# Index items inside projection blocks, c rows between the halves of x, and a four-bank start of the MLP

## What was changed

Five things are moved. The index items of a block, which followed it, are issued inside it: in a `features_chunk` one behind each product group kk = 1 to 6, in a `tokens_chunk` one behind token block 0, one behind 1 and two behind 2; ScalarE takes them one slot earlier. The first rows on c stand between the two pairs of x row blocks, ahead of which only the first block of x is turned before the small rows. The first root is spread before the last rows and the sums. In the second norm the last square is not added to the others but summed by TensorE on its own. The first MLP unit runs four slices of h across all four banks, then the other four bank by bank; its step stands outside the loop.

```diff
--- before.py
+++ after.py
@@ -558,7 +558,7 @@
                 if Q_IQ + 4 <= q < Q_LOOP:
                     j = q - Q_IQ - 4
                     take_iq(IQ_ORDER[4 + j], 4 + j, pj[:, j, :], q)
-                for n in items_at(q):
+                for n in items_at(q + 1):
                     index_relu(n)
                 if Q_LOOP <= q < Q_WO:
                     g, r = divmod(q - Q_LOOP, PER_GQ)
@@ -590,9 +590,12 @@
 
             act.dma_start(rows[0:96, 0, :], b_ada).then_inc(rows_landed, 16)
             act.dma_start(rows[0:V_ROWS, 1, :], vecs).then_inc(rows_landed, 16)
-            act.wait_ge(rows_taken, 2)
-            act.activation(csilu[:, 1, :], vec[:, V_C:V_C + KT], ACT.Exp, scale=-1.0).then_inc(silu_exp, 1)
             for tb in range(NB):
+                if tb == 1:
+                    act.wait_ge(rows_taken, 2)
+                    act.activation(csilu[:, 1, :], vec[:, V_C:V_C + KT], ACT.Exp, scale=-1.0).then_inc(silu_exp, 1)
+                if tb == 2:
+                    take_first(0, 0)
                 act.wait_ge(x_landed[tb % 2], 16 * (tb // 2 + 1))
                 need(act, x_squared, tb)
                 act.activation(x_junk[:], x_nat[:, tb % 2, :], ACT.Square,
@@ -603,8 +606,7 @@
                                    pj[:, q, :].rearrange("p (k t) -> p k t", k=4), ACT.Copy).then_inc(x_taken, 1)
             for cc in range(4):
                 if cc == 0:
-                    for sec in range(2):
-                        take_first(0, sec)
+                    take_first(0, 1)
                 for j in range(4):
                     if cc > 0 and j % 2 == 0:
                         take_first(cc, j // 2)
@@ -778,14 +780,13 @@
                 if cc == 0:
                     dve.wait_ge(x_squared, NB)
                     dve.tensor_scalar(ms[:, 0:NB], ms[:, 0:NB], 1.0 / D, EPS, ALU.mult, ALU.add).then_inc(ms_ready, 1)
-                take_first_mods(cc)
-                dve.wait_ge(mod_taken, 2 * cc + 2)
-                fold(4 * cc, 0, KT, V_N1, 4)
-                if cc == 0:
                     spread(ms, diag1, 1)
                     dve.wait_ge(rstd_spread, 1)
                     own.link(dve.tensor_copy(rstd1[:], pa[:, 2, :]))
                     dve.wait_ge(x_taken, 16)
+                take_first_mods(cc)
+                dve.wait_ge(mod_taken, 2 * cc + 2)
+                fold(4 * cc, 0, KT, V_N1, 4)
                 for m in range(5):
                     kt = 4 * cc + m
                     if m < 4:
@@ -1028,12 +1029,14 @@
                     dve.wait_ge(added, v + 1)
                     if t == 0:
                         own.link(dve.tensor_tensor(ss[:], resid[:, t, :], resid[:, t, :], ALU.mult))
-                    else:
+                    elif t < KT - 1:
                         own.link(dve.tensor_tensor(sq[:, 0, :], resid[:, t, :], resid[:, t, :], ALU.mult))
-                        if t < KT - 1:
+                        if t < KT - 2:
                             own.link(dve.tensor_tensor(ss[:], ss[:], sq[:, 0, :], ALU.add))
                         else:
                             dve.tensor_tensor(ss[:], ss[:], sq[:, 0, :], ALU.add).then_inc(ss_ready, 1)
+                    else:
+                        dve.tensor_tensor(sq[:, 1, :], resid[:, t, :], resid[:, t, :], ALU.mult).then_inc(ss_ready, 1)
 
             def ret_state(k):
                 dve.wait_ge(state_done, k + 1)
@@ -1143,7 +1146,7 @@
             def turn(dst, src):
                 return pe.transpose(dst, src, ident)
 
-            def tokens_chunk(u, j, k0, is_first, is_last, freed, count):
+            def tokens_chunk(u, j, k0, is_first, is_last, freed, count, items=()):
 
                 pe.wait_ge(lo_done, 4 * u + j + 1)
                 for tb in range(NB):
@@ -1157,9 +1160,12 @@
                                        is_first and j == 0 and kk == 0, is_last and j == 3 and kk == 1)
                     if is_last and j == 3 and tb < 3:
                         last.then_inc(proj_done, 1)
-                last.then_inc(chunk_used, 1)
-
-            def features_chunk(q, src, k0, bank, start, stop, ready=None, count=0, trip=0):
+                    if tb == NB - 1:
+                        last.then_inc(chunk_used, 1)
+                    for n in items[slice(*((0, 1), (1, 2), (2, 4), (4, 4))[tb])]:
+                        index_item(n)
+
+            def features_chunk(q, src, k0, bank, start, stop, ready=None, count=0, trip=0, items=()):
 
                 j = q % 4
                 pe.wait_ge(lo_done, q + 1 + 32 * trip)
@@ -1168,21 +1174,23 @@
                         pe.wait_ge(ready, count + kk + 1)
                     last = product(bank, [w[:, j, P * kk:P * kk + P] for w in (w_hi, w_lo)],
                                    [src[:, k0 + kk, s, :] for s in (HI, LO)], start and kk == 0, stop and kk == 7)
-                last.then_inc(chunk_used, 1)
+                    if kk == 7:
+                        last.then_inc(chunk_used, 1)
+                    for n in items[kk - 1:kk] if kk else ():
+                        index_item(n)
 
 
             pe.wait_ge(const_landed, 16)
-            pe.wait_ge(rows_landed, 32)
-            pe.transpose(pa[:, 0, 0:96], rows[0:96, 0, :], con[0:96, C_ID:C_ID + 96]).then_inc(rows_turned, 1)
-            pe.transpose(pa[:, 1, 0:V_ROWS], rows[0:V_ROWS, 1, :],
-                         con[0:V_ROWS, C_ID:C_ID + V_ROWS]).then_inc(rows_turned, 1)
-            for tb in range(NB):
+
+            def turn_x(tb):
+
                 pe.wait_ge(x_landed[tb % 2], 16 * (tb // 2 + 1))
                 for q in range(4):
                     need(pe, x_taken, 4 * tb + q - 3)
                     for m in range(4):
                         last = turn(pj[:, q, P * m:P * m + P], x_nat[:, tb % 2, P * (4 * q + m):P * (4 * q + m + 1)])
                     last.then_inc(x_turned, 1)
+
             def spread(diag, count):
 
                 pe.wait_ge(diag_ready, count)
@@ -1240,18 +1248,30 @@
                                    [h[:, kt, s, :] for s in (HI, LO)], kt == 0, kt == KT - 1)
                 last.then_inc(chunk_used, 1)
 
-            for cc in range(5):
+            turn_x(0)
+            pe.wait_ge(rows_landed, 32)
+            pe.transpose(pa[:, 0, 0:96], rows[0:96, 0, :], con[0:96, C_ID:C_ID + 96]).then_inc(rows_turned, 1)
+            pe.transpose(pa[:, 1, 0:V_ROWS], rows[0:V_ROWS, 1, :],
+                         con[0:V_ROWS, C_ID:C_ID + V_ROWS]).then_inc(rows_turned, 1)
+            turn_x(1)
+            for t in range(4):
+                first_rows(0, t)
+            turn_x(2)
+            turn_x(3)
+            for t in range(4, 7):
+                first_rows(0, t)
+            spread(diag1, NB)
+            first_rows(0, 7)
+            sum_first(0)
+            pe.wait_ge(x_taken, 16)
+            for cc in range(1, 5):
                 for s in range(4):
                     if cc < 4:
                         for t in ((0, 1, 2, 3), (4, 5), (6, 7), ())[s]:
                             first_rows(cc, t)
                         if s == 3:
                             sum_first(cc)
-                    if cc > 0:
-                        early_chunk(4 * (cc - 1) + s)
-                if cc == 0:
-                    spread(diag1, NB)
-                    pe.wait_ge(x_taken, 16)
+                    early_chunk(4 * (cc - 1) + s)
 
             for j in range(4):
                 pe.wait_ge(lo_done, Q_SMALL + j + 1)
@@ -1323,14 +1343,12 @@
                 hf, j = divmod(q - Q_IQ, 4)
                 if hf == 0:
                     pe.wait_ge(proj_free, 4 + j + 1)
-                features_chunk(q, h, 8 * hf, pj[:, j, :], hf == 0, hf == 1)
+                features_chunk(q, h, 8 * hf, pj[:, j, :], hf == 0, hf == 1, items=items_at(q))
                 if q == Q_IQ + 2:
                     pe.wait_ge(ik_ready, 8)
                     for tb in range(NB):
                         last = turn(pa[:, 0, P * tb:P * tb + P], ik2[:, tb].rearrange("p a b -> p (a b)"))
                     last.then_inc(ik_turned, 1)
-                for n in items_at(q):
-                    index_item(n)
                 for n in ada_pieces_at(q):
                     ada_group(n)
                 for n in ada_sum_at(q):
@@ -1387,9 +1405,7 @@
                     freed, count = (v_taken, 4 * g - 4) if g else (iq_ready, 4)
                 else:
                     freed, count = proj_free, 8 + 16 * g + 4 * (group - 1)
-                tokens_chunk(q // 4, q % 4, 8 * hf, hf == 0, hf == 1, freed, count)
-                for n in items_at(q):
-                    index_item(n)
+                tokens_chunk(q // 4, q % 4, 8 * hf, hf == 0, hf == 1, freed, count, items_at(q))
                 if r == Q_TURN_AT:
                     q_transposes(g)
                 if r in TURNS_AT:
@@ -1470,9 +1486,12 @@
                     ret_back(7)
 
 
-            pe.wait_ge(ss_ready, 1)
-            for tb in range(NB):
```

(30 more changed lines are left out.)

## What the kernel has to compute

```python
mod = silu(c) @ w_ada + b_ada                      # six sections of 2048
h = rms_norm(x, norm1_g) * (1 + scale1) + shift1
rq, rk, rv, rg, dq, dk, dv, iq, ik, iw = split(h @ w_in)
y_ret = silu(rg) * layer_norm(retention(rotate(rq), rotate(rk), rv)) * ret_beta
# index score: 16 heads of 64; the best 128 keys of each query are kept
score = einsum('bqhs,bqh->bqs', relu(einsum('bqhd,bsd->bqhs', iq, rms_norm(ik))), iw)
y_dsa = attention(dq, dk, dv, top_k(score, 128)) * dsa_beta
x = x + gate1 * (concat(y_ret, y_dsa) @ w_out)
h = rms_norm(x, norm2_g) * (1 + scale2) + shift2
return x + gate2 * (square(relu(h @ w_mlp1)) @ w_mlp2)   # w_mlp1: 2048 x 8192
```

## Where the time went without the edit

| what | before |
|---|---|
| time, median of 3 runs | 2603.3 us (2598.88 to 2604.12) |
| the profiled execution: its own time | 2593.34 us |
| the profiled execution: its span | 2591.5 us |
| TensorE matmul busy (PE) | 2470.3 us, 95% of the span |
| TensorE weight load busy (PEld) | 1950.5 us, 75% |
| VectorE, ScalarE, GpSimd busy | 803.0, 624.1, 964.3 us |
| the chain that ended last | PE 91%, DVE 4%, issue 2%, DMA 2%, ACT 1% |
| mean granted TensorE clock | 0.976 of full speed |

### One profiled run, no edit

How to read it: one execution, slowest core, us unless ns; L and a number is a source line. 1 busy time by engine, 2 the same in 40 slices (tenths; PEclk the granted TensorE clock), 3 DMA queues, 4 the chain that set the end, 5 groups by cost and what they waited for, 6 DMA issues and landing times.

```text
span 2591.5 us, 27939 instructions
## 1 busy us (share of the span) xinstructions
PE 2470.3 (95%) x11430; PEld 1950.5 (75%) x11430; DVE 803.0 (31%) x1239; ACT 624.1 (24%) x822; POOL 964.3 (37%) x414
## 2 busy tenths in 40 slices
PE   4999778999999989999999999999999999999999
PEld 2686456777767778777888888888888888888887
DVE  2222347531213347675211203112112122131221
ACT  3222221222112222213212213222122122221222
POOL 1233113323433223343444444444444444444442
PEclk7999889999999999999999999999999999999999
DMA  8953225546564464122232232232332322322331
GB/s 328 358 194 130 98 98 192 194 163 215 195 217 157 166 215 133 66 96 82 88 94 95 92 97 97 98 98 98 98 98 98 98 98 98 98 98 98 98 112 51
DMA packets 183701, 343.00 MB, mean 132 GB/s; under 512 B 4337, under 2 KB 31124, under 8 KB 182804
## 3 DMA queue, kind: packets, MB, share of 16 engines
q1 hardware_dynamic: 174944, 336.77, 38.1%
q10 hardware_dynamic: 8628, 4.28, 0.6%
HBM read 324.26 MB, written 16.78 MB: 132 GB/s over the span
## 4 chain that ended last, share of the span: by engine, by line
PE 91%; DVE 4%; issue 2%; DMA 2%; ACT 1%; SPq 0%; POOL 0%; ACTq 0%; DVEq 0%
PE pj L1140 53%; PE pa L1140 29%; PE pa L1202 4%; PE pa L1144 1%; DVE sq L1116 1%; PE pa L1355 1%; DMA resid<-xT_dram 1%; PE pa L1317 1%; PE pa L1377 1%; PE pa L1196 0%; PE pj L1144 0%; DMA rows<-vecs 0%; DVE junk L810 0%; DMA ada_first<-w_ada_in 0%; SPq L386 0%
## 5 line engine op out<-in xcount | busy, mean ns | idle before, releaser
L681 POOL TENSOR_TENSOR w_lo<-raw,w_hi 128x1024 fp32r<-128x1024 f32 (+1 forms) x396 | 945.8, 2389 | 1558.5 <-ACT w_hi L477 1558.5
L477 ACT ACTIVATE w_hi<-raw 128x1024 fp32r<-128x1024 f32 (+1 forms) x396 | 416.8, 1054 | 1750.4 <-PE pj L1140 1181.4
L1140 PE MATMUL pj<-h,w_hi 128*128 128x512 f32 x1664 | 524.5, 397 | 8.9 <-DVE h L774 4.6
L1140 PE MATMUL pj<-w_hi,h 128*128 128x512 f32 (+1 forms) x1536 | 494.5, 395 | 3.0 <-DVE rot L920 3.0
L1140 PEld LDWEIGHTS pj<-w_hi,h 128*128 128x128 f32 x1536 | 290.8, 193 | 121.4 <-issue 57.0
L1140 PEld LDWEIGHTS pj<-h,w_hi 128*128 128x128 f32 x1664 | 315.0, 191 | 84.0 <-issue 14.1
L1140 PE MATMUL pa<-h,w_hi 128*128 128x512 f32 x1152 | 357.3, 392 | 0.0
L1140 PE MATMUL pj<-h,w_lo 128*128 128x512 f32 x832 | 327.4, 394 | 0.0
L1140 PE MATMUL pj<-mid,w_hi 128*128 128x512 f32 x1024 | 317.7, 391 | 5.6 <-DVE mid L1120 5.6
L1116 DVE TENSOR_TENSOR sq<-relu 128x512 f32<-128x512 f32 x64 | 160.5, 2507 | 519.5 <-ACT relu L637 519.5
L1140 PE MATMUL pa<-mid,w_hi 128*128 128x512 f32 x1024 | 316.1, 390 | 0.0
(11 more groups left out here) (159 smaller groups left out, 1577.8 us busy)
## 6 DMA issues: line engine op xcount, KB each, us to landing
raw<-w_mlp_in SPq DMA_DIRECT2D x64, 2048.0 KB, 8.7
ada_rows<-w_ada_in SPq DMA_DIRECT2D x64, 1024.0 KB, 5.0
raw<-w_in_in SPq DMA_DIRECT2D x22, 2048.0 KB, 8.1
ada_first<-w_ada_in SPq DMA_DIRECT2D x32, 1024.0 KB, 9.1
raw<-w_out_in SPq DMA_DIRECT2D x8, 2048.0 KB, 8.3
ret<-ret_dram SPq DMA_DIRECT2D x32, 256.0 KB, 4.1
raw<-w_in_in SPq DMA_DIRECT2D x4, 1792.0 KB, 13.9
x_nat<-x_in SPq DMA_DIRECT2D x4, 1024.0 KB, 7.5
```

Of the source, the lines that this page charges most:

```text
L477: act.activation(split_chunk(w_hi, u, j), raw_chunk(u, j), ACT.Copy).then_inc(hi_done, 1)
L681: pool.tensor_tensor(split_chunk(w_lo, u, j), raw_chunk(u, j), split_chunk(w_hi, u, j).bitcast(F32), ALU.subtract).then_inc(lo_done, 1)
L1140: last = pe.matmul(dst, lhs[a], rhs[b], start=start and n == 0, stop=stop and n == 2)
```

## Forecast, written ahead of the run

TensorE was taken to set the end almost everywhere, through its idle time and clock, with transfers setting the pace at the start. Index 45, start 7 and second norm 7 us sum to 59 us, from 2603.3 to 2544 us, range 2526 to 2566.

## On the chip

The kernel now needs 1.4% less time.

| | before | changed |
|---|---|---|
| time, median of 4 runs each | 2602.27 us (2598.88 to 2604.12) | 2565.03 us (2563.05 to 2567.05) |
| ratio to before | 1 | 0.9858, 95% interval 0.9841 to 0.9875 |
| the profiled execution: its own time | 2593.34 us | 2567.05 us |
| the profiled execution: its span | 2591.5 us | 2565.2 us |
| TensorE matmul busy | 2470.3 us, 95% | 2487.0 us, 97% |

The kernel is 37.2 us faster, which is 1.4%. The forecast was 2.3%, and its chance of 0.96 stood on "faster"; where changes under 2% count as the same, this one does. The profiled execution of before is itself 8.9 us under the median of its kernel, so the two traces differ by 26.3 us only. Inside a trace, stretches are compared by the work that is in both kernels.

What follows compares the result with a forecast made beforehand.

Steps and rivals of the forecast that it cites:

- Index items: Stretch from 230 to 375 us: index work under projection products returns idle time and clock, 45 us after a reserve.
- the 8 us "for what remains of the wait behind the last item and for 48 switches": Index stretch: reserve held back from the gain for remaining waiting and for switches between item and projection, 8 us.
- the 53 us that the prediction had before it kept 8 us back: Index stretch, at best: 37.4 us of TensorE idle time plus about 15.6 us of clock.
- The way to a slower kernel that the prediction feared: Index stretch: single items stall TensorE over 1.5 us each for bank or weight, 72 us, 2616 us; slower 0.02.
- Start: Kernel start: using raw rows earlier fills the transfer hole at 20 to 40 us; later transfers limit it to 7 us.
- The earlier root: Kernel start: the spread root no longer stands between sums and h; part of the start's 7 us.
- Second norm: TensorE's waits for ss (4.37 us) and h (2.47 us) shrink through the skipped addition and four banks, 7 us in all.
- 3.5 and about 5 us less a loss at the weights: Second norm: skipped addition 3.5 us, four banks about 5 us, but next unit's w_hi waits behind sixteen slices; 7 us.

## Review

### Why the prediction stayed within its range and missed two terms

Forecast: 2544 us, range 2526 to 2566, faster. Measured: 2565.0 us, 37.2 us faster in place of 59. That is inside the range by 1 us, and one of the four executions, at 2567.05 us, lay outside: the total held by luck as much as by its terms. The main cause of the gain is the index stretch: with the items inside the blocks and nothing else changed the kernel took 2565.4 us against 2601.3, 35.9 us less.

- **Index items, forecast 45 us, measured 33.2 us by the traces and 35.9 us alone.** The mechanism was right: with the items issued inside the blocks, what ScalarE and VectorE do with them runs under large products. The idle time behind the bursts (26.0 us ahead of the groups on c, 7.0 us ahead of their sums) went to zero, and the granted clock of the stretch rose from 0.85 to 1.00.

  The term that failed is the 8 us "for what remains of the wait behind the last item and for 48 switches". No wait remained, but every place where items stand between large products costs more than that term allows, and the change has too many places. The two items of a pair use the upper and the lower 64 rows of the array and run at the same time. The change issues 36 of 48 items alone, each then taking the time of a pair: the index products filled 37.5 us of TensorE's time, in pairs 22.0 us, at the same mean of 535 to 537 ns. Issuing them in pairs inside the blocks brought 17.6 us more (2547.4 us), and the stretch, measured between GpSimd's blocks 27 and 38, then took 98.5 us in place of the 151.4 us of before. That is the 53 us that the prediction had before it kept 8 us back.

  The 17.6 us are not the pairing alone: by an estimate from the timelines about 0.3 us of each place is the way from large products to items and back (a pair adds 0.73 us between large products and 0.43 us within a burst), so 18 places fewer save some 5 us in this way and about 12 us by running two items at once. The 8 us for 48 switches were 0.17 us each.

  That pairs overlap could have been read from the trace of before: 96 products of 512 ns in 21.0 us of busy time. The Trainium skill states under "TensorEngine Tiling (Array Packing)", section "Key Properties", that tiles of the array run independently, loads and products in parallel; the trace agrees, 0.70 us for one item of 256 columns and for two. The same section says that a change of the tiling mode drains TensorE; the trace allows for a short drain, within the 0.3 us above.

  The way to a slower kernel that the prediction feared, over 1.5 us of stall for each single item, did not come: TensorE had no idle time in the stretch, and a single item added 0.72 us at 256 columns to 1.15 us at 512, its own work included.
- **Start, forecast 7 us, measured 7.2 us.** The reasoning agrees with the traces: 7.4 us of transfer capacity were unused between 20 and 40 us, and the share rose to 1.02 and 1.04 there, and to 1.04 from 10 to 60 us in place of 0.88. That the number fits so closely is in part luck: four traces with the new start reach the same place in the work over a spread of 7 us, on the mean 6.8 us ahead of four with the old one. The earlier root did come off the way (h began 1.8 us behind its sums in place of 10.6), but with transfers at that share it can hardly have brought more. No run has this part by itself, or the rows and the root apart.
- **Second norm, forecast 7 us, measured 6.2 us.** The last square without an addition cut the wait for the sum from 4.37 to 0.79 us, 2.8 us in all since the root's own wait grew from 2.25 to 3.02 us; the four banks brought 3.3 us in the trace. With the MLP part put back the kernel took 2.8 us more than the changed kernel with its stalls taken away. The prediction's own terms, 3.5 and about 5 us less a loss at the weights, were each somewhat too large.
- **What the prediction left out: the loop of the MLP, 18.7 us lost by the traces, 15.1 us by the times.** It took "its step stands outside the loop" as free; no term of its sum is for the code's place. That step put 1,574 TensorE instructions more ahead of the loop and so moved the loop's head to the last 5 instructions ahead of a fetch boundary. At each of five jumps back TensorE ran one product and stood for 2.2 to 2.8 us, and the next products often ran slowly.

  The trace shows what it stood for: at the first jump a fetch of 16 KiB of instructions starts 0.3 us behind the one product and lasts 0.96 us, and the products go on 1.4 us later. The kernel before fetches at its jumps too, but 43 instructions of work hide it.

  With 16 idle instructions ahead of it all the changed kernel took 2549.9 us in place of 2565.0: the head then stands behind the boundary, the loop touches one block less, and its trace holds no instruction fetch at all from the first jump to the end of the loop (61 packets on that queue in place of 106). The kernel before with 38 idle instructions, and so with its head 5 ahead of the boundary, rose from 2601.3 to 2618.3 us, and with 28, 15 ahead of it, to 2606.9 us.

  The Trainium skill, "Runtime: NRT & Kernel Launch", section "Instruction fetch mechanics", states that instructions come in blocks of 16 KiB, 256 instructions, and that a taken branch to code outside the fetched window waits for it. The trace agrees with the block: every fetch has 16,384 bytes, they are 28.3 us apart in the loop, the time of 258 instructions, and a head 15 instructions ahead of the boundary stalled behind its sixth product. It differs in that the head's own instructions ran without a delay of over 0.13 us and the wait came at the next block.

Two omissions thus explain the distance. By the traces, 59 less 12 (index), less 1 (norm), less 19 (loop) gives 27 us, and the traces differ by 26.3 us. The times differ by 37.2 us, as the profiled execution of before was 8.9 us under its kernel's median. The other executions of before show a mean granted clock of 0.972 to 0.974, the profiled one 0.976. In another trace of the same code (28 idle instructions more) 5.6 us of the difference have arisen by GpSimd's block 38, at the start and in the index stretch; why executions differ there no run shows.

### What to carry to other kernels

Before small products are spread between large ones, look whether they ran in pairs: busy time far below count times mean says that they run at the same time, and then they should be moved pair by pair. Each place also costs the way over and back, here about 0.3 us. When code is added ahead of a long hardware loop, or a step is peeled off, look in the trace at the first microseconds behind each jump back; a gap "on issue" at the same product of each trip was here a matter of where the loop's head lies, and a few idle instructions in a place where the engine waits anyway removed it. The packets of the instruction queue say which case it is: best is a head whose loop touches so few blocks that nothing is fetched in it, and next best one with some 3 us of work ahead of the first boundary. Compare single parts of a change alone: here three of them summed to nothing and the fourth was the whole result.

### What the runs showed of the hardware that was not expected

- The stall at a jump back depends on the distance from the loop's head to the next block boundary: with 5 instructions 2.1 to 2.8 us over three kernels, with 15 between 0.9 and 1.5 us, with 27 at most 0.22 us, with 43 none at the boundary. The six products at 15 instructions are 1.4 us of work, the twelve at 27 are 2.7 us: the first instructions of the next block run 2.4 to 3.3 us behind the head's first product, and work in the head's block hides that much.
- All these kernels fetch nine blocks of 16 KiB in each repeated trip, though they fetched the same 1,597 instructions in the trip before. The kernel with its head 245 instructions ahead of a boundary fetches none from the first jump to the end of the loop. By the places of the heads the loop touches eight blocks in the first case and seven in the second; in these runs a loop over eight blocks was not kept and one over seven was. No run has a shorter or longer loop.
- A stall costs more than its length: the granted clock of the six microseconds around the first was 0.72, and with gaps of 2.2 to 2.8 us the trips were 2.7 to 4.6 us longer, 18.7 / 5 = 3.7 us on the mean.
- VectorE was slow beside a running GpSimd: the four diagonals of the root took 6.31 us before, at 52.56 us beside GpSimd's w_lo, and 0.87 us at 32.38 us in the changed kernel, where GpSimd stood still. In return the first step towards the first two slices of h (times gain and root), now beside w_lo, took 5.03 us for both where 1.42 us were enough before.
